# Moving a bias product into another accumulator bank, and half a weight copy to VectorE

**Profiler page.** How to read it: one execution, slowest core, us unless ns; L and a number is a source line. 1 busy time by engine, 2 the same in 40 slices (tenths; PEclk the granted TensorE clock), 3 DMA queues, 4 the chain that set the end, 5 groups by cost and what they waited for, 6 DMA issues and landing times.

```text
span 571.4 us, 10568 instructions; the slowest of 8 cores (569.6 to 571.4 us)
## 1 busy us (share of the span) xinstructions
PE 561.1 (98%) x4300; PEld 539.9 (94%) x4300; DVE 432.4 (76%) x777; ACT 311.2 (54%) x484; POOL 1.7 (0%) x8
## 2 busy tenths in 40 slices
PE   8999999999999999999999999999999999999995
PEld 7989989898998989989999999999999999999995
DVE  4789996786969474936848888889999888885652
ACT  4785556365535215435338564656776666657540
POOL 1000000000000000000000000000000000000000
PEclk9999999999999999999999999999999999999998
DMA  8981114030300003355323664554676555546742
GB/s 257 255 247 48 47 64 112 1 111 1 111 1 2 1 0 111 118 178 169 95 108 110 186 198 169 163 171 148 192 223 210 187 186 182 183 153 223 220 149 73
DMA packets 26912, 76.61 MB, mean 134 GB/s; under 512 B 2288, under 2 KB 9712, under 8 KB 26864
## 3 DMA queue, kind: packets, MB, share of 16 engines
q1 hardware_dynamic: 26864, 75.94, 42.7%
HBM read 74.88 MB, written 1.05 MB: 133 GB/s over the span
## 4 chain that ended last, share of the span: by engine, by line
PE 92%; SPq 3%; DMA 3%; DVE 1%; issue 0%; ACT 0%; DVEq 0%; POOL 0%; ACTq 0%; POOLq 0%
PE bank L1274 23%; PE bank L1267 23%; PE bank L1268 23%; PE bank L1387 4%; PE bank L1388 4%; PE bank L1389 4%; DMA masks<-masks_in 3%; PE bank L1423 2%; SPq L407 2%; SPq L392 1%; PE bank L1499 1%; PE bank L1402 1%; PE bank L1483 1%; PE bank L1485 1%; PE bank L1484 1%
## 5 line engine op out<-in xcount | busy, mean ns | idle before, releaser
L763 DVE TENSOR_TENSOR w_lo<-raw,w_hi 128x1024 fp32r<-128x1024 f32 x116 | 141.5, 1222 | 68.3 <-ACT w_hi L445 68.3
L445 ACT ACTIVATE w_hi<-raw 128x1024 fp32r<-128x1024 f32 x116 | 122.4, 1057 | 70.4 <-PE bank L1274 40.0
L1267 PE MATMUL bank<-h_hi,w_hi 128*128 128x258 f32 x528 | 129.7, 283 | 0.0
L1268 PE MATMUL bank<-h_lo,w_hi 128*128 128x258 f32 x528 | 129.3, 282 | 0.0
L1268 PEld LDWEIGHTS bank<-h_lo,w_hi 128*128 128x128 f32 x528 | 99.6, 189 | 0.1
L1267 PEld LDWEIGHTS bank<-h_hi,w_hi 128*128 128x128 f32 x528 | 99.6, 189 | 0.1
L1274 PE MATMUL bank<-h_hi,w_lo 128*128 128x258 f32 x528 | 74.3, 283 | 0.0
L1274 PEld LDWEIGHTS bank<-h_hi,w_lo 128*128 128x128 f32 x528 | 68.0, 189 | 0.0
L1267 PE MATMUL bank<-h_hi,res_hi 128*128 128x256 f32 x248 | 60.6, 285 | 0.0
L1268 PE MATMUL bank<-h_lo,res_hi 128*128 128x256 f32 x248 | 59.2, 279 | 0.0
L1268 PEld LDWEIGHTS bank<-h_lo,res_hi 128*128 128x128 f32 x248 | 46.9, 189 | 0.0
(11 more groups left out here) (285 smaller groups left out, 1012.0 us busy)
## 6 DMA issues: line engine op xcount, KB each, us to landing
raw<-w_units SPq DMA_DIRECT2D x119, 512.0 KB, 4.2
x_in<-x_t SPq DMA_DIRECT2D x7, 1024.0 KB, 8.5
staged<-w_units SPq DMA_DIRECT2D x5, 512.0 KB, 11.7
x_early<-x_t SPq DMA_DIRECT2D x2, 512.0 KB, 8.5
out<-fin SPq DMA_DIRECT2D x4, 256.0 KB, 2.6
masks<-masks_in SPq DMA_DIRECT2D x1, 512.0 KB, 14.9
gm_w<-gm_wt SPq DMA_DIRECT2D x1, 256.0 KB, 14.1
lnb_row<-ln_b SPq DMA_DIRECT2D x1, 256.0 KB, 9.4
```

Source lines behind the costliest of these rows:

```text
L445: act.activation(dst[:, :, :], src[:, :, :], ACT.Copy).then_inc(hi_made, 1)
L763: dve.tensor_tensor(lo[:, :, :], place_of(u)[0][:, :, :], hi[:, :, :].bitcast(F32), ALU.subtract).then_inc(lo_made, 1)
L1267: pe.matmul(dst, hi[:, k, :], rhs_hi(k), start=first and n == 0, stop=False)
L1268: pe.matmul(dst, hi[:, k, :], rhs_lo(k), start=False, stop=False)
```

**Old kernel.**

- time, median of 3 runs: 573.25 us (572.47 to 573.35)
- profiled execution: 573.14 us, span 571.4 us (cores 569.6 to 571.4)
- TensorE busy: 561.1 us, 98% of the span
- VectorE busy: 432.4 us, 76%
- ScalarE busy: 311.2 us, 54%
- mean granted TensorE clock, by core: 0.994 to 0.997
- TensorE's idle time, its largest parts: 1.2 us on ScalarE's `res_hi` (L540), 1.1 us on GpSimd's `gm_w` (L430), 1.1 us on VectorE's `ones` (L869), 0.8, 0.4 and 0.4 us in the last stages

**Reference program.**

```python
# one layer: RMSNorm, one input projection, gMLP mixer + HGRN2 recurrence, merge, ConvFFN, RMSNorm
h = _rmsnorm(x, mix_norm)
z = h @ w_in
u, v, q, f, i, og, gates = _split_cols(z, IN_SIZES)
# gMLP branch: LayerNorm(v) = vhat * g + b, then a 128x128 mixing matrix for each head
mask = pos[:, None] >= pos[None, :]
w = jnp.where(mask[None], ws, 0.0)
mixed = jnp.einsum('hij,bnjhd->bnihd', w, vb) + bs.T[None, None, :, :, None]
# the part of `mixed` that comes from b alone, plus bs, is what the kernel keeps in gm_b
# HGRN2 branch: forget = lb + (1 - lb) * sigmoid(f); k = (1 - lb) * sigmoid(-f)
#   state = exp(G_last) * state + sum over tokens of k * exp(G_last - G) * v,  v = i
y = sigmoid(gate_a) * (a @ w_br_gm) + sigmoid(gate_b) * (b @ w_br_hg)
x = x + y @ w_out
x = x + _conv_ffn(_rmsnorm(x, ffn_norm), w_up, conv_w, conv_b, w_down)
out = _rmsnorm(x, final_norm)
```

**Modification.** The bias product goes from its place before tile 1 into tile 1, behind the second forget column, and from bank 6 to bank 3. It waits for the two value blocks of tile 0 to have been copied out of their banks. VectorE's addition that reads it goes from tile 0's last keys to the end of the loop body of tile 1's last column. TensorE's second value block of tile 1, which writes bank 3, gets a wait for that addition, and the state update of tile 0 loses its own. Apart from that, the high part of the second half of weight unit 0 is copied by VectorE and no longer by ScalarE.

```diff
--- before.py
+++ after.py
@@ -538,10 +538,9 @@
             first_hi(0, k)
         act.wait_ge(raw_in[0], 16)
         act.activation(res_hi[0][:, CHUNKS[0], :], raw[0][:, CHUNKS[0], :], ACT.Copy).then_inc(first_hi_made, 1)
-        first_hi(0, 3)
-        act.activation(res_hi[0][:, CHUNKS[1], :], raw[0][:, CHUNKS[1], :], ACT.Copy).then_inc(hi_made, 1)
-        for k in range(4, KD):
+        for k in range(3, KD):
             first_hi(0, k)
+        act.wait_ge(hi_made, 1)
         split_hi(1)
         split_hi(2)
         square(0)
@@ -891,6 +890,7 @@
         for k in range(3):
             first_lo(0, k)
         first_unit(CHUNKS[0], first_hi_made, first_lo_made)
+        dve.tensor_copy(res_hi[0][:, CHUNKS[1], :], raw[0][:, CHUNKS[1], :]).then_inc(hi_made, 1)
         first_lo(0, 3)
         first_unit(CHUNKS[1], hi_made, lo_made)
         for k in range(4, KD):
@@ -917,8 +917,6 @@
         gates_of(0, 2)
         decayed_keys(0, 2)
 
-        dve.wait_ge(bias_done, 1)
-        dve.tensor_tensor(gm_b[:, :, :], blocks(bank[6][:, :]), blocks(bs_row[:, :]), ALU.add).then_inc(bias_made, 1)
         gates_of(0, 3)
         decayed_keys(0, 3)
         first_scale(1, 1)
@@ -940,6 +938,9 @@
                     lower_sum(2)
                 if n == 1 and h < 2:
                     first_scale(1, h + 2)
+                if n == 1 and h == 3:
+                    dve.wait_ge(bias_done, 1)
+                    dve.tensor_tensor(gm_b[:, :, :], blocks(bank[3][:, :]), blocks(bs_row[:, :]), ALU.add).then_inc(bias_made, 1)
                 if nxt and h == (2 if n == 1 else 1):
                     normalise(n + 1)
             if n < OWN:
@@ -1371,6 +1372,8 @@
             backwards = n == OWN and b == 1
             if n:
                 pe.wait_ge(i_used, 2 * (n - 1) + b + 1)
+            if n == 1 and b == 1:
+                pe.wait_ge(bias_made, 1)
             if backwards:
                 pe.wait_ge(back_made, 2)
             dst = bank[2 + b][:, :]
@@ -1408,8 +1411,6 @@
             pe.wait_ge(i_used, 2 * n + 2)
             if n:
                 pe.wait_ge(state_made, n)
-            else:
-                pe.wait_ge(bias_made, 1)
             if n == PRE:
 
                 pe.wait_ge(col_used, COL_KB + 1)
@@ -1433,11 +1434,6 @@
         first_values()
         values(0, 1)
 
-        pe.wait_ge(gm_w_cut, 1)
-        for h in range(NH):
-            cols = slice(h * P, (h + 1) * P)
-            mm = pe.matmul(bank[6][:, cols], lnb_row[:, cols], gm_w[:, h, :], start=True, stop=True)
-        mm.then_inc(bias_done, 1)
         first_factors(1)
         for n in range(1, TILES):
             forget_column(n, 0)
@@ -1445,6 +1441,12 @@
                 update(n - 1)
             forget_column(n, 1)
             if n == 1:
+                pe.wait_ge(gm_w_cut, 1)
+                pe.wait_ge(i_used, 2)
+                for h in range(NH):
+                    cols = slice(h * P, (h + 1) * P)
+                    mm = pe.matmul(bank[3][:, cols], lnb_row[:, cols], gm_w[:, h, :], start=True, stop=True)
+                mm.then_inc(bias_done, 1)
                 flip_keys(0, 0)
             forget_column(n, 2, between=(lambda: spread_sums(n + 1)) if 1 < n < OWN else None)
             if n == 1:
```

**After the run.** Change in run time: +1.2%.

| | before | after |
|---|---|---|
| median time | 573.23 us (572.47 to 573.35, 4 runs) | 580.6 us (580.28 to 580.88 in 3 runs, and one of 644.61 us) |
| ratio, 95% interval | 1 | 1.0122 (1.0108 to 1.0137) |
| span of the slowest core | 571.4 us | 579.1 us |
| TensorE busy | 561.1 us | 565.3 us |
| mean granted clock, by core | 0.994 to 0.997 | 0.988 to 0.994 |

The run of 644.61 us is a disturbed one, with the cores of one die at a lower clock; medians count such runs, ratios and intervals leave them out, and the median of the other three runs is 580.32 us. The forecast was 577.4 us with a range of 576.2 to 580.3 us: the direction was right, but the time lies 3.2 us above the likeliest value and 0.3 us above the upper end of the range (580.32 us lies on it).

What follows compares the result with a forecast made beforehand. TensorE was taken to bound the kernel where the change acts. A 3.8 us later second value block, a possible 0 to 0.4 us from the copy and a clock risk of 1 to 3 us led to 577.4 us, range 576.2 to 580.3 us.

Steps and rivals of the forecast that it cites:

- TensorE stands still about 4 us: Tile 1's second value block: TensorE arrives near 57.0 us, waits for VectorE's addition ending near 61.1 us.
- VectorE gains 1.5 us: VectorE through tile 1's last decayed keys: 0.90 us idle plus 0.6 us addition gained, keys ending near 60.4 us.
- TensorE is idle 1.06 us before the bias product, and the change takes that wait away: Ahead of tile 1: idle 1.06 us for late masked weights plus the 1.16 us product leave, 2.2 us together.
- the 0.3 us that the forecast booked as a gain: Through tile 1's second column: first column about 1.3 us sooner, product back for about 1 us, 0.3 us gained.
- The clock: After the 4 us stall at tile 1's second value block: possible half-speed run, a risk of 1 to 3 us more.
- 573.25 + 3.8: The 3.8 us: tile 1's second value block starting at 61.1 instead of 57.3 us, with no later waits to absorb it.
- The copy on VectorE, forecast at 0 to 0.4 us: Tile 1's first column: half-unit copy, at most 0.68 us, delays the low halves, adding 0 to 0.4 us.

**Why the direction was right and the size was not.**

**The main cause.** The second value block of tile 1 writes bank 3, and since the change it must wait until VectorE has read the bias product out of it. VectorE does that behind the last decayed keys of tile 1. TensorE stands idle for 3.8 us and starts the block 4.5 us late, at 61.79 in place of 57.27 us (at its pace of 0.23 us for each product it would have begun at 57.79 us, so 0.5 us was lost before it got there and 4.0 us by the wait); the idle time also brings the granted clock down to 0.50, and the block takes 8.12 in place of 5.44 us. With the addition alone put behind tile 1's first keys, everything else of the change left in, the kernel took 573.9 us and not 580.6 us (572.7 us for the kernel before in the same session). With only the bias product and its addition moved, and the copy left on ScalarE, it took 580.55 us.

**"TensorE stands still about 4 us" was right, its two ends were not.** It was read from the order of VectorE's work: the addition was placed behind keys that ended at 61.9 us before, while TensorE wanted the bank at 57 us. The forecast had TensorE at the block near 57.0 us and waiting until 61.1 us; it got there at 57.8 us and waited until 61.79 us. Both ends came 0.7 to 0.8 us late, so that the length agrees so well is partly luck.

**"VectorE gains 1.5 us" was right for its own chain, but the chain began late.** From the diagonals for tile 1 to the last keys of tile 1 VectorE took 24.4 us (36.22 to 60.60), and 26.0 us before (35.46 to 61.45): 1.6 us gained. But the diagonals started 0.76 us later than before, so the keys end at 61.1 us, only 0.9 us sooner. This made 0.6 to 0.7 us of the miss. The start of the diagonals lies between 35.5 and 37.1 us on the slowest cores of the seven profiles, with the copy on either engine. Its spread is wider than the 0.34 us that the copy adds to the first column (below), so what share the copy has in the 0.76 us stays open.

**"TensorE is idle 1.06 us before the bias product, and the change takes that wait away" was true of one core only.** The page shows the slowest core. On the other seven cores of the kernel before, the product followed without a wait for the masked weights and filled the time in which the diagonals for tile 1 were not ready. TensorE on core 0, before and after:

```profile
35.36 1.05 PE L1439 MATMUL bank<-gm_w,lnb_row 128*128 128x128 f32 x8
36.28 0.70 PE L1315 MATMUL bank<-diag,ones 128*128 128x256 f32 x2
```

```profile
36.18 0.70 PE L1316 MATMUL bank<-diag,ones 128*128 128x256 f32 x2 [0.78 <-DVE diag L807]
```

Its place taken away, TensorE waits 0.7 to 0.8 us for the diagonals on every core, and pays 0.9 us for the product later (42.95 to 43.84 us on the slowest core). So instead of the 0.3 us that the forecast booked as a gain, the traces show the same work and 0.7 to 0.8 us of new idle time on those seven cores: on core 0 the step behind the product began at 36.28 us before and at 36.18 us after, 0.1 us sooner for 0.9 us that come back. With the addition put behind the first keys of tile 1, and with that the wait gone, this cost stands alone: from the diagonals' product to the end of tile 1's values TensorE takes 26.3 to 26.5 us and not 25.4 to 25.6 us. The time of that kernel, 573.9 us against 572.7 us, fits it, but its ratio of 1.0014 (0.9994 to 1.0033) doesn't settle it.

**The clock was the term that was mis-sized.** The forecast named it as a risk of 1 to 3 us, and all but left it out of its likeliest time: 573.25 + 3.8 is 577.1 us, and 577.4 us was said, so that at most 0.3 us stood for it. It happened on all eight cores and cost 1.7 to 2.9 us of the block's length, 2.7 us on the slowest. With the idle time filled by 17 products that nobody reads, the block started as late behind VectorE's diagonals, ran at full clock in 5.6 us, and the kernel took 577.7 us: the forecast's sum, nearly exactly, is the time of a kernel whose clock doesn't fall. The rows to see it were there: at the kernel's end the clock stood at 0.50 from 568.0 us on, 1.8 us after TensorE's last product (566.2 us), with waits of 0.4 and 0.8 us ahead of it:

```profile
565.34 0.88 PE L1663 MATMUL bank<-diag,ones 128*128 128x128 f32 x4 [0.80 <-DVE diag L1239]
```

The idle time of 4 us that was forecast is twice as long, so the fall was the likelier case and belonged in the sum. The Trainium skill, TensorE: Matmul & The Clock Gate, section "What's actually happening", says that the clock is passed at half rate or in full, by how busy TensorE has been lately. By that rule, the traces agree: full stretches at 1.00 and 0.50, and products of 512 columns every 0.23 us at the one and every 0.43 us at the other.

**The copy on VectorE, forecast at 0 to 0.4 us, delays the first column by 0.34 us and doesn't show in the time.** With the copy alone given to VectorE, 4.00 to 4.01 us pass from VectorE's first low half to the end of the first column on all eight cores, and 3.66 to 3.67 us in the kernel before. The time was 573.08 us against 572.71 us, ratio 1.0003 (0.9985 to 1.0021). The copy itself took 0.42 us, against 0.69 us for a subtraction of the same shape that the forecast had used as a bound. The Trainium skill, VectorE: DVE Perf Modes, section "The perf-mode tier table", has a float32 copy between SBUF tiles in twice the rate of an operation with two input tensors; the trace shows a ratio of 1.6 for these 512 elements.

**What it adds up to.** On the slowest core: 4.5 us late start and 2.7 us slow block are 7.2 us at the end of tile 1, where the span grew by 7.7 us in all. The last 0.5 us lies at the kernel's end and not in what was changed: from those flips to the last stage both kernels take 500.3 us. There the clock fell before TensorE's last four products in the profile after, and they took 1.23 in place of 0.88 us; two cores of the kernel before show the same (1.19 and 1.22 us). The rest is 0.16 us behind the last product.

**What to carry to other kernels.**

When a product is moved into a bank that others share, look for the instruction of the *reading* engine that frees it, and place it on that engine's own timeline: the bank is free when that queue gets there, not when the product is done. Here the same read three forget columns earlier in VectorE's queue was worth 6.7 us. A new idle time of TensorE can cost its length and then the clock on top (here 4.0 and 2.7 us), so put both into the sum; where the time is that of the slowest of eight cores, one core on which the clock falls is enough, and with waits of about 2 us it fell on three. Before booking the removal of a wait as a gain, look whether all cores have it, and what the moved work was hiding.

**What was not expected of the hardware.**

- With VectorE's addition put directly ahead of the last keys of tile 1, TensorE waited 1.9 to 2.2 us for it. The clock came down on three of eight cores and stayed up on five; the two with the longest wait, 2.16 us, kept it. With the waits of 3.8 to 4.1 us of the changed kernel it fell on all eight, but the block took from 7.15 to 8.32 us there, so the price of a fall differed by 1.2 us between cores. The fall can also come late: on core 3 of the kernel with the shorter wait TensorE had started again at 59.90 us, and the clock fell after 61 us, as its windows show:

```profile
59.00:61.00 2.00, 1.10 (x5) 0.96 (x6) 1.93 (x5) 1.64 (x2) 0.00 (x0) 1.00 0.00 0
61.00:62.00 1.00, 1.00 (x4) 0.75 (x3) 0.96 (x4) 0.00 (x0) 0.00 (x0) 0.54 0.00 0
62.00:64.00 2.00, 2.00 (x6) 1.60 (x5) 2.00 (x3) 0.00 (x0) 0.00 (x0) 0.50 0.00 0
64.00:65.00 1.00, 1.00 (x5) 0.76 (x5) 1.00 (x5) 0.00 (x0) 0.00 (x0) 0.76 0.00 0
```

  The Trainium skill, TensorE: Matmul & The Clock Gate, section "What's actually happening", says that the window by which the clock is set is free-running, and that the point of a change varies for that reason. By that rule, cores with the same wait can differ; these eight do.

- Work that nobody needs can make the kernel faster: 17 extra products in an idle stretch took the time from 580.6 to 577.7 us.
